# A four-branch decoder trunk: delta decays from running-sum rows, key norms from gram diagonals, and another order of VectorE's work

**Trace summary.** How to read it: one execution, slowest core, us unless ns; L and a number is a source line. 1 busy time by engine, 2 the same in 40 slices (tenths; PEclk the granted TensorE clock), 3 DMA queues, 4 the chain that set the end, 5 groups by cost and what they waited for, 6 DMA issues and landing times.

```text
span 2916.0 us, 46745 instructions
## 1 busy us (share of the span) xinstructions
PE 2869.0 (98%) x17852; PEld 2562.9 (88%) x17852; DVE 1977.4 (68%) x3177; ACT 1574.0 (54%) x2401; POOL 422.3 (14%) x637
## 2 busy tenths in 40 slices
PE   7999999999999999999999999999999999999998
PEld 6899999999998888888889999999999888888887
DVE  6887788778875555555567877788778755555554
ACT  6556665666564444444556556655665644444443
POOL 3223132213200000000011332123211000000000
PEclk9999999999999999999999999999999999999999
DMA  6676677677766666666656766676667666666655
GB/s 163 163 172 166 175 181 174 164 177 179 175 175 195 194 194 195 193 192 185 192 129 165 178 171 174 172 179 171 171 171 181 181 195 195 192 192 195 194 180 166
DMA packets 636367, 521.56 MB, mean 179 GB/s; under 512 B 26480, under 2 KB 504496, under 8 KB 635760
## 3 DMA queue, kind: packets, MB, share of 16 engines
q1 hardware_dynamic: 612944, 483.46, 59.1%
q0 software_dynamic: 22816, 34.00, 6.8%
q10 hardware_dynamic: 384, 1.11, 0.1%
HBM read 487.02 MB, written 2.10 MB: 168 GB/s over the span
## 4 chain that ended last, share of the span: by engine, by line
PE 65%; issue 26%; DVE 4%; ACT 2%; DVEq 1%; POOL 1%; DMA 1%; ACTq 0%; POOLq 0%
PE PJ L1794 42%; PE S L1794 16%; PE RA L1794 3%; PE GB L1794 2%; DVE mix L1367 1%; DVE w_lo L1223 1%; POOL gnorm L585 0%; POOL w_lo L500 0%; DVE region L1402 0%; ACT w_lo L649 0%; DVE region L1404 0%; DVE region L1405 0%; DVEq L1406 0%; DVE region L1412 0%; DVEq L1413 0%
## 5 line engine op out<-in xcount | busy, mean ns | idle before, releaser
L1223 DVE TENSOR_TENSOR w_lo<-raw_w,w_hi 128x1024 fp32r<-128x1024 f32 (+1 forms) x912 | 1055.3, 1160 | 757.3 <-ACT w_hi L651 729.9
L651 ACT ACTIVATE w_hi<-raw_w 128x1024 fp32r<-128x1024 f32 x912 | 962.5, 1058 | 791.4 <-PE PJ L1794 342.5
L1794 PE MATMUL PJ<-h_hi,w_hi 128*128 128x256 f32 x2560 | 744.7, 291 | 1.6 <-DMA w_lo<-raw_w 1.6
L1794 PE MATMUL PJ<-h_hi,w_lo 128*128 128x256 f32 x2560 | 724.5, 283 | 0.0
L1794 PE MATMUL PJ<-h_lo,w_hi 128*128 128x256 f32 x2560 | 724.3, 283 | 0.0
L1794 PEld LDWEIGHTS PJ<-h_hi,w_hi 128*128 128x128 f32 x2560 | 490.4, 192 | 9.7 <-issue 6.8
L1794 PEld LDWEIGHTS PJ<-h_lo,w_hi 128*128 128x128 f32 x2560 | 490.6, 192 | 0.0
L1794 PEld LDWEIGHTS PJ<-h_hi,w_lo 128*128 128x128 f32 x2560 | 489.9, 191 | 0.0
L1794 PE MATMUL PJ<-w_hi,h_hi 128*128 128x512 f32 x1152 | 461.5, 401 | 1.9 <-DVE h_lo L1698 1.9
L1794 PE MATMUL PJ<-w_hi,h_lo 128*128 128x512 f32 x1152 | 450.4, 391 | 0.0
L1794 PE MATMUL PJ<-w_lo,h_hi 128*128 128x512 f32 x1152 | 449.9, 391 | 0.0
(11 more groups left out here) (386 smaller groups left out, 3988.6 us busy)
## 6 DMA issues: line engine op xcount, KB each, us to landing
raw_w<-w_in SPq DMA_DIRECT2D x576, 512.0 KB, 3.9
raw_w<-w_in SPq DMA_DIRECT2D x512, 128.0 KB, 2.7
raw_w<-w_branch SPq DMA_DIRECT2D x128, 512.0 KB, 4.2
raw_w<-w_out SPq DMA_DIRECT2D x64, 512.0 KB, 4.1
w_lo<-raw_w POOLq DMA_DIRECT2D x112, 256.0 KB, 4.3
raw_w<-s_glu_w SPq DMA_DIRECT2D x16, 512.0 KB, 4.5
ret_decay<-c_ret POOLq DMA_DIRECT2D x16, 128.0 KB, 3.8
out<-x_tok SPq DMA_DIRECT2D x4, 512.0 KB, 4.0
```

Of the source, the lines that this page charges most:

```text
L651: A_(w_hi[i % RING][:, :, :], raw_w[i % RING][:, :, :], ACT.Copy).then_inc(hi_ready, 1)
L1223: TT(w_lo[i % RING][:, 0:ks, :], raw_w[i % RING][:, 0:ks, :], w_hi[i % RING][:, 0:ks, :].bitcast(f32), ALU.subtract).then_inc(raw_used[i % ...
L1794: return nc.tensor.matmul(o, w, m, start=start, stop=stop)
```

**Old kernel.**

- time, median of 3: 2918.37 us (2918.34 to 2919.71)
- profiled execution: 2917.88 us, span 2916.0 us, granted clock 0.998
- TensorE busy: 2869.0 us (98%)
- VectorE busy: 1977.4 us (68%)
- ScalarE busy: 1574.0 us (54%)
- GpSimd busy: 422.3 us (14%)
- longest wait of TensorE: 11.2 us for the first vectors from memory
- TensorE on VectorE's masked key product (line 1536): 4.3 us in 12 waits
- VectorE on TensorE before the rotations (line 1402): 15.9 us in 15 waits

**Computes.**

```python
# gated DeltaNet, per head and chunk
q, k = l2norm(q) * dk ** -0.5, l2norm(k)          # after a causal convolution and SiLU
gc = cumsum(g)                                    # g <= 0, the log of the decay
decay[i, j] = exp(gc[i] - gc[j]) if i >= j else 0
a = strictly_lower(beta * (k @ k.T) * decay)      # (I + a) is inverted
attn = (q @ k.T) * decay
# retention, at the end of a head
o = (o - mean(o)) * rsqrt(var(o) + EPS)
y_d = o * silu(g)
```

**Modification.** TensorE makes the running sums of g as two rows (`g_rows`) ahead of the second projection, instead of three products behind it and two later ones. VectorE subtracts the column sums and clips (`decay_logs`), and ScalarE raises the results behind its third look-ahead. The k norms are read by VectorE from the diagonal of the k grams, which come one projection earlier and need all rotations to have read their banks; the q norms stay a product. VectorE's order is new: decay logs and retention normalization ahead of the first rotations, the second rotations and taps ahead of the ninth slot's low part.

```diff
-                    def decays_t():
-                        act.wait_ge(gb_w, gb0 + 1)
-                        A_(dec_t[:, 0:3:2, :], GB[:, 0:2 * P].rearrange("p (a n) -> p a n", a=2), ACT.Exp).then_inc(dec_raised, 1)
-                        A_(dec_t[:, 1, :], GB[:, 2 * P:3 * P], ACT.Exp, bias=unit_cols[:, u, C_SUF0:C_SUF0 + 1]).then_inc(gb_r, 1)
-
-                    def decays_s():
-                        act.wait_ge(gb_w, gb0 + 2)
-                        A_(dec_s[:, :, :], GB[:, 0:2 * P].rearrange("p (a n) -> p a n", a=2), ACT.Exp).then_inc(gb_r, 1)
+                    def decays():
+
+                        act.wait_ge(dec_logs, n1)
+                        A_(dec_t[:, :, :], dec_t[:, :, :], ACT.Exp).then_inc(dec_raised, 1)
+                        A_(dec_s[:, :, :], dec_s[:, :, :], ACT.Exp, scale=-1.0).then_inc(dec_s_ready, 1)
...
                         stage_u()
                         ahead(1)
-                        act.wait_ge(gdn_qkv_used, n1)
-                        decays_t()
                         ahead(2)
-                        decays_s()
+                        decays()
                         stage_conv(B_GK, 0)
                         act.drain().then_inc(conv_staged, 1)
                         ahead(3)
-                        silu_conv(0, gk2)
+                        silu_conv(0)
...
+                    def decay_logs():
+
+                        dve.wait_ge(gb_w, gb0 + 1)
+                        for a in range(2):
+                            row, at = GB[:, a * P:(a + 1) * P], unit_cols[:, u, C_GC0 + a:C_GC0 + a + 1]
+                            TS(dec_t[:, 2 * a, :], row, at, 0.0, ALU.subtract, ALU.min)
+                            TS(dec_s[:, a, :], row, at, 0.0, ALU.subtract, ALU.max)
+                        TS(dec_t[:, 1, :], GB[:, P:2 * P], unit_cols[:, u, C_SUF0:C_SUF0 + 1], None, ALU.add).then_inc(
+                            gb_r, 1)
+                        dve.drain().then_inc(dec_logs, 1)
...
                         ret_variance(u - 1)
+                        decay_logs()
+                        ret_normalize(u - 1)
                         dve.wait_ge(sincos_ready, n1)
                         s5_turn(0)
-                        ret_normalize(u - 1)
                         ahead(2)
                         s5_add(0)
                         conv_taps(0)
                         ahead(3)
-                        ahead(4)
                         s5_turn(1)
                         conv_taps(1)
+                        ahead(4)
+                        ahead(5)
                         ret_finish(u - 1)
-                        ahead(5)
                         s5_add(1)
 
-                    dve.wait_ge(gb_w, gb0 + 3)
-                    TS(gnorm[:, :], GB[:, 0:4], EPS, None, ALU.add).then_inc(gb_r, 1)
+                    dve.wait_ge(ga_w, ga0 + 1)
+                    for a in range(2):
+                        STT(vt[:, :], GA[:, a * P:(a + 1) * P], 1.0, ident, ALU.mult, ALU.mult,
+                            accum_out=gnorm[:, a:a + 1])
+                        dve.drain()
+                    TS(gnorm[:, 0:2], gnorm[:, 0:2], EPS, None, ALU.add)
+                    dve.wait_ge(gb_w, gb0 + 2)
+                    TS(gnorm[:, 2:4], GB[:, 0:2], EPS, None, ALU.add).then_inc(gb_r, 1)
                     dve.drain().then_inc(gsum_ready, 1)
...
                     def g_gram_k():
+                        pe.wait_ge(conv_done, cv0 + 1)
                         gdn_bank(0)
                         if n:
-                            pe.wait_ge(sa_r, sa0 + 3)
+                            pe.wait_ge(sa_r, sa0 + 4)
...
                         project(0)
                         s_turn()
                         g_turn(u - 1)
+                        g_rows()
                         project(1)
-                        g_decay_t()
                         r_out(u - 1)
                         project(2)
                         s_bu_all()
-                        g_decay_s()
                         project(3)
                         r_turn(u - 1)
                         project(4)
                         project(5)
                         project(6)
+                        g_gram_k()
                         project(7)
                     g_norms()
-                    g_gram_k()
```

More of the change, by code:

```diff
@@ L117 @@
 NCOL = 7
-GA_N, GB_N, HA_N, RA_N, SA_N = 20, 4, 11, 3, 4
+GA_N, GB_N, HA_N, RA_N, SA_N = 20, 3, 11, 3, 4
 INPUTS = ['x', 'positions', 'norm_w', 'w_in', 'gdn_conv_w', 'gdn_a_log', 'gdn_dt_bias', 'gdn_norm_w',
@@ L255, in trunk_kernel @@
         gate_s = mix[:, :, :].rearrange("p (a b) n -> p a (b n)", a=2)
-        g_later = in_work(2, P)
-        g_bc = sq[:, 2, :]
+        g_wide = in_work(2, P)
         dec_t = in_work(3, P)
@@ L381, in trunk_kernel @@
         spread_ready, dec_raised, dec_masked = sem("spread_ready"), sem("dec_raised"), sem("dec_masked")
+        dec_logs, dec_s_ready = sem("dec_logs"), sem("dec_s_ready")
         conv_staged, conv_summed, conv_done = sem("conv_staged"), sem("conv_summed"), sem("conv_done")
@@ L733, in spread_gates @@
                     for a in range(2):
-                        A_(g_later[:, a, :], after, ACT.Copy, scale=gate_g[:, a, ds(v, 1)])
-                    A_(g_bc, ones[:, :], ACT.Copy, scale=gate_g[:, 1, ds(v, 1)])
+                        A_(g_wide[:, a, :], ones[:, :], ACT.Copy, scale=gate_g[:, a, ds(v, 1)])
                     act.drain().then_inc(spread_ready, 1)
@@ L925, in _ @@
                     act.drain().then_inc(ha_r, 1)
-                    act.wait_ge(gb_w, gb0 + 4)
+                    act.wait_ge(gb_w, gb0 + 3)
                     for a in range(2):
@@ L1531, in _ @@
                     dve.wait_ge(ga_w, ga0 + 1)
-                    dve.wait_ge(gb_r, gb0 + 3)
+                    dve.wait_ge(dec_s_ready, n1)
                     for a in range(2):
@@ L1917, in gdn_bank, with g_rows @@
                         pe.wait_ge(ga_r, ga0 + (stage + 1))
-                    def g_decay_t():
-                        pe.wait_ge(cols_ready, l1)
+                    def g_rows():
                         pe.wait_ge(spread_ready, n1)
@@ L1924, in g_decay_t @@
                         for a in range(2):
[L1925 to L1931, removed]
+                            last = MM(GB[:, a * P:(a + 1) * P], g_wide[:, a, :], upto)
                         last.then_inc(gb_w, 1)
@@ L1935, in g_norms @@
                         pe.wait_ge(conv_done, cv0 + 2)
[L1936 to L1939, removed]
+                        pe.wait_ge(gb_r, gb0 + 2)
+                        for a in range(2):
+                            last = MM(GB[:, a:a + 1], gq2[:, a * P:(a + 1) * P], ones[:, 0:1])
                         last.then_inc(gb_w, 1)
                     def g_gram_k():
+                        pe.wait_ge(conv_done, cv0 + 1)
                         gdn_bank(0)
                         if n:
-                            pe.wait_ge(sa_r, sa0 + 3)
+                            pe.wait_ge(sa_r, sa0 + 4)
                         for a in range(2):
@@ L1951, in g_values @@
                         pe.wait_ge(conv_done, cv0 + 3)
-                        pe.wait_ge(gb_r, gb0 + 4)
+                        pe.wait_ge(gb_r, gb0 + 3)
                         for a in range(2):
```

**After the run.** The kernel now needs 1.8% more time.

The changed kernel took 2971.4 us (median of 4 runs, 2969.9 to 2973.3) against 2918.7 us for the kernel before: a ratio of 1.0182, 95% interval 1.0168 to 1.0196. It is 52.7 us slower.

A forecast was written before the change was run, and what follows sets the result against it. TensorE is 98% busy, but VectorE paces the stretch to the q grams in 14 units. A loss of 3.5 us in each, 49 us, less 2 us for the two first units, gave 2966 us, between 2940 and 2982.

The forecast's parts named there:

- GpSimd's untouched order decides: GpSimd's queue: masking raised decays (0.75 us) before the retention's inverse root (0.70 us) makes VectorE's rotations start 5 us later.
- The row sums: ScalarE and GpSimd: look-ahead ends 351.1 us, load 1.28, exponential about 0.5; raised near 353.1, masked 354.0, root 354.8.
- The size in a unit: VectorE's path to the q grams: about 4 us later, less what the new order gives back, 3.5 us a unit.
- the 49 us of the forecast: Units that follow another one: 3.5 us lost in each of 14, 49 us in all.
- The two first units of the layers: Units with none ahead of them: 2 us to be taken off the loss.
- Near even: VectorE: seven small operations added a unit, against idle time filled by reordering (1.14 us before the rotations), about cancel.
- the 1 us that the prediction took: TensorE, each unit: three of five products dropped save 0.67 us, two norm products less; some 1 us.
- a sum of 15 us if nothing waited: TensorE, whole launch: removed products save 15 us in 16 units if nothing waited.
- the three places that the prediction named: TensorE was to wait at the retention's turn, the k grams (needing the second rotations) and the q grams.
- the strongest way to the other side: VectorE makes up the delay in idle time before the q grams: 2908 us; faster by over 0.2% had chance 0.11.

**Why the prediction was right, and where its terms were off.**

**The main cause.** A reordering put the retention normalization ahead of VectorE's rotations, while the decays are now raised later, and GpSimd masks the raised decays before it takes the inverse root that the normalization needs. VectorE waited 3.0 us for that root in each of 14 units, 42.5 us in all, where it had waited for nothing. With the two GpSimd steps swapped, and nothing else, the time fell from 2971.4 to 2935.0 us; with the normalization alone put back behind the rotations it fell to 2930.2 us. The kernel before takes 2918.7 us. So the forecast step, that GpSimd's untouched order decides, held.

**The row sums held.** The prediction added, for the time at which the root is there, on ScalarE and GpSimd: the third look-ahead, a table load of 1.28 us, an exponential of about 0.5, a mask of 0.75 and a root of 0.70. The trace after has this chain without a gap: the table load began at 359.09 us, the exponential took 0.52, the mask 0.73 and the root 0.70, and the normalization began at 362.42, 3.3 us behind the start of the table load. The Trainium skill ("ScalarE: Activation LUTs", section "What ACT_TABLE_LOAD costs") gives 1283 ns for the load, and the trace agrees with 1.28 us; it adds 1380 ns of drain to every switch, and here the trace does not: the exponential began 0.02 us after the load's end. By that drain the root would have come later still, by an estimated 1.4 us.

**The size in a unit was somewhat high.** The forecast took 3.5 us a unit. A plain interval, from one unit's inverse roots of the norms to the next unit's at a granted clock of 1.00, grew from 97.6 to 100.6 us, which is 3.0. That makes 42 us in 14 units.

**The total was right partly by luck.** The other 10 us come from terms that the sum had not. Four of the 14 intervals grew by 3.6 to 5.4 us rather than about 3.0, and there the trace shows a lower granted clock (0.97 to 0.99), so that the 14 together grew by 48.2 us, near the 49 us of the forecast. The two first units of the layers were to give 2 us back; instead the inverse roots of the norms of the first unit came 1.3 us later, and the stretch from the first layer's last unit to the second layer's first grew by 2.7 us (756.5 to 759.2). In the second layer's first unit TensorE waits 6.0 us for the squared queries; there all kernels with the decay logs waited 6.0 to 6.2 us and those without them 0.4 us at most, so it goes with the logs, but it was not undone by itself.

**"Near even" for VectorE's added work held in a plain unit, but not over the launch.** The prediction held that the seven small operations and the idle time filled by the new order would about cancel. Four stretches from one unit to the next show it (length, then busy time of TensorE, TensorE's weight loads, VectorE, ScalarE and GpSimd, then granted clock, DMA share and GB/s): the kernel before, the kernel before with the new order alone, and two of the changed kernel with the root taken ahead of the mask.

```profile
270.66:368.14 97.48, 97.31 (x739) 91.56 (x737) 77.64 (x148) 60.45 (x108) 26.22 (x38) 1.00 0.70 174
```

```profile
172.64:269.44 96.80, 96.80 (x738) 91.54 (x738) 77.53 (x148) 60.54 (x108) 26.62 (x38) 1.00 0.69 175
```

```profile
470.96:568.62 97.66, 95.91 (x729) 90.45 (x728) 79.19 (x158) 59.40 (x105) 25.93 (x38) 1.00 0.69 171
568.62:667.85 99.23, 97.47 (x728) 92.00 (x728) 79.15 (x158) 59.39 (x105) 25.27 (x38) 0.98 0.69 173
```

The order alone takes 0.7 us off, the rest of the change puts 0.9 us on: near even, as forecast. Nine of the 14 intervals are like that and grew by 1.3 us together. But with the root in time the kernel took 2935.0 us, 17 us more than the kernel before measured beside it (2917.8 us). Of the 13.5 us by which its profiled execution is longer, 10.0 us lie in the other five intervals, where the granted clock was 0.97 or 0.98, and 2.4 us in the stretches up to each layer's first unit. The lower clock is a term that the prediction had at nothing.

Neither half of the added work makes this loss by itself. The decay logs with the order took 2917.8 us, 8.6 us more than the order alone (2909.3 us); 12 of the 14 intervals grew by 1.7 us together, and most of the cost stands at the start of the two layers. The gram diagonals with the order took 2910.4 us. With the order alone VectorE stands waiting 0.47 us for TensorE's norm products, and the diagonals, 0.8 us of work, find some room there. With the logs that room is gone, TensorE waits for VectorE at the q grams (8.4 us in 14 waits), and whatever VectorE does more ahead of them is paid (29.0 us in 15 waits with both), more than its length where the clock falls behind the wait. That these waits make the clock fall is read from their order in time; no run separates the two.

**Where the removed products went.** TensorE did less: in a plain unit its busy time fell from 97.3 to 96.3 us, the 1 us that the prediction took; over the launch it fell by 7.0 us, against a sum of 15 us if nothing waited, since products at the lower clock take longer. All of it, and more, became waiting at the retention's turn, the k grams and the q grams (22.8, 13.0 and 28.0 us), the three places that the prediction named, since VectorE and not TensorE ends that stretch. That part of the forecast, and that the strongest way to the other side (2908 us, the products showing in full) does not happen, held.

**What to carry to other kernels.**

Before a consumer is moved earlier, look at the whole queue of the engine that feeds it: a step that is quick and long done today can stand behind another whose input has just been made later. Where TensorE is 98% busy but one stretch of each pass is paced by another engine, taking work off TensorE there and giving some to the pacing engine gains nothing and can lose; put slack back on the pacing engine first (here, by the order alone), and count what every added operation takes from it. A wait that moves from one place to another on TensorE can cost nothing: judge by which wait comes last. And compare single units before totals: here a plain unit was even, and most of what was left of the loss stood in units with a lower clock.

**What the runs showed of the hardware that was not expected.**

A wait of TensorE cost more than its length where its clock fell behind it. In the kernel with the root taken first, TensorE waited 2.10 us ahead of the q grams of the first layer's last unit, and these took 1.65 us instead of 0.92 (timeline, start us, duration us; then the stretches around it, with busy time of each engine, granted clock, DMA share and GB/s):

```profile
670.80 1.65 PE L1805 MATMUL S<-mix 128*128 128x256 f32 x4 [2.10 <-DVE work L1547]
```

```profile
664.00:668.00 4.00, 4.00 (x36) 4.00 (x35) 3.48 (x11) 3.76 (x7) 0.15 (x1) 1.00 0.68 164
668.00:672.00 4.00, 1.90 (x9) 1.52 (x9) 3.07 (x10) 1.28 (x2) 4.00 (x7) 0.84 0.81 168
672.00:676.00 4.00, 4.00 (x28) 4.00 (x27) 2.52 (x4) 0.00 (x0) 3.67 (x7) 0.73 0.63 147
676.00:680.00 4.00, 4.00 (x36) 4.00 (x34) 3.33 (x7) 1.84 (x5) 1.85 (x4) 1.00 0.95 255
```

The granted clock was 1.00, then 0.84 and 0.73 in the stretches of the wait and behind it, so for part of them the engine ran at 1.2 instead of 2.4 GHz, and then 1.00 again. In the same unit of the changed kernel, behind a wait of 2.10 us, it was 0.69 in the 4 us that followed; that interval grew by 5.4 us instead of 3.0. The length of the wait alone does not tell which units are hit. Two others of the kernel with the root first:

```profile
375.87 0.92 PE L1805 MATMUL S<-mix 128*128 128x256 f32 x4 [1.73 <-DVE work L1547]
571.20 1.17 PE L1805 MATMUL S<-mix 128*128 128x256 f32 x4 [1.76 <-DVE work L1547]
```

Behind the first the clock stayed at 1.00 and the interval was plain, at 97.7 us; behind the second it was 0.57 in the next 4 us and the interval took 99.2 us. With the normalization put back instead, TensorE waited about 1.6 us at the turn and little at the q grams, and of the 14 intervals only the first of each layer had a lower clock; that kernel is 5 us faster (2930.2 against 2935.0 us), though its plain interval is longer (97.9 against 97.7 us). The Trainium skill ("TensorE: Matmul & The Clock Gate", section "HAM oscillation — how this bites in real kernels") describes a kernel in which each wait for data, there of 3 to 5 us, is followed by products at the lower clock. The trace agrees in part: here waits of 1.76 and 2.10 us were followed by the lower clock, and only in some units.
